# Starting two output tiles of a transformer layer before the norm's root is known

### What is the reference?

```python
def rmsnorm(x, g):
    xf = x.astype(jnp.float32)
    y = xf * lax.rsqrt(jnp.mean(xf * xf, axis=-1, keepdims=True) + EPS)
    return (y * g.astype(jnp.float32)).astype(x.dtype)

def modulate(x, cond, g, w_mod, b_mod):
    mod = jax.nn.silu(cond) @ w_mod + b_mod
    shift, scale, gate = jnp.split(mod[:, None, :], 3, axis=-1)
    return rmsnorm(x, g) * (1 + scale) + shift, gate

def project(x, cond, g, w_mod, b_mod, w_in):
    h, gate = modulate(x, cond, g, w_mod, b_mod)
    return split_proj(h @ w_in), gate
...
        xp, ck, cv, dk, dv = context_layer(xp, c_ctx, ...)
        xs = latent_layer(xs, c, ...)
```

### What does the change do?

For the feature tiles 0 to 3 the first two output tiles now take x times the scale without the root ("u", high and low part). The shift of these tiles rides along as four extra columns of the matmuls for chunk 0 (high and low in `EXTRA` columns), is put aside, and is added where the banks are copied out. When the root is known VectorE multiplies each of the six banks by it. The feature tiles 4 to 7 then enter with finished h. h of the tiles 0 to 3 is made afterwards for the other output tiles, and the third output tile goes feature by feature in the order 4 to 7, 0 to 3, with its weight tile permuted on the host. The loads are reordered: modulation weights, x and projection weights alternate.

```diff
+EXTRA = 4
+U_TILES = KT // 2
+MADE = [4, 5, 0, 6, 1, 7, 2, 3]
+LOWS = [4, 5, 6, 0, 7, 1, 2, 3]
+THIRD = [4, 5, 6, 7, 0, 1, 2, 3]
...
+        def first_bank(n, c):
+            return 3 * n + c
+
+        def first_tokens(n, c):
+
+            at = EXTRA if c == 0 else 0
+            return psum[:, first_bank(n, c), at:at + CH]
+
+        def made(k, i):
+
+            return len(PARTS) * MADE.index(k) + i + 1
+
+        def lowered(k, i):
+
+            return len(PARTS) * LOWS.index(k) + i + 1
+
+        def make_first_high(act, k, i):
+
+            act.wait_ge(signals[0].scaled, made(k, i))
+            if k < U_TILES - 1:
+                act.wait_ge(u_used, k + 1)
+            elif k < U_TILES:
+                act.wait_ge(u_done, 2 * NCH)
+            for cols, cnd in PARTS[i]:
+                last = nc.scalar.activation(h_hi[:, k, cols], first_scaled[MADE.index(k) % 2][:, cols], ACT.Identity,
+                                            bias=mods[:, 0, k, cnd:cnd + 1])
+            last.then_inc(signals[0].h_hi_ready, 1)
...
+            def load_rows(k):
                 if k >= 3:
                     sp.wait_ge(wmod_used, k - 2)
                 sp.dma_start(wmod_sb[:, k % 3], w_mod0[k]).then_inc(wmod_in[k % 3], 16)
-                if k < 2:
-                    load_weights(sp, 0, k)
+
+            def load_first(k):
+                sp.dma_start(xy[:, k], xT[k]).then_inc(x_in[k], 16)
+
+            sp.dma_start(cond_sb, cond).then_inc(cond_in, 16)
+            load_rows(0)
+            sp.dma_start(ident[:, :], ident_c).then_inc(consts_in, 16)
+            load_first(0)
+            sp.dma_start(bmod_sb, b_mod).then_inc(consts_in, 16)
+            sp.dma_start(layer_g[:, :, :], norm_g).then_inc(consts_in, 16)
+            load_weights(sp, 0, 0)
+            load_weights(sp, 0, 1)
+            load_first(1)
+            load_first(2)
+            load_rows(1)
+            load_first(3)
+            load_first(4)
+            load_rows(2)
+            load_first(5)
+            load_first(6)
+            load_first(7)
+            for k in range(3, KT):
+                load_rows(k)
+            sp.wait_ge(signals[0].lo_ready, 3)
+            load_weights(sp, 0, 2)
...
+            def u_high(k, i):
+                act.wait_ge(x_in[k], 16)
+                act.wait_ge(u_scaled, k + 1)
+                for cols, cnd in PARTS[i]:
+                    last = nc.scalar.activation(h_hi[:, k, cols], xy[:, k, cols], ACT.Identity,
+                                                scale=mods[:, 0, KT + k, cnd:cnd + 1])
+                last.then_inc(u_hi_ready, 1)
...
+            act.wait_ge(cond_in, 16)
+            nc.scalar.activation(tanh_c, cond_sb, ACT.Tanh, scale=0.5).then_inc(cond_tanh, 1)
             copy_row(0)
-            high_half(act, 0, 1)
+            high_half(act, 0, 0, (0,))
+            u_high(0, 0)
+            high_half(act, 0, 1, (0,))
+            u_high(0, 1)
+            square(0)
+            square(1)
+            square(2)
             copy_row(1)
+            u_high(1, 0)
+            u_high(1, 1)
+            high_half(act, 0, 0, (1,))
+            high_half(act, 0, 1, (1,))
+            square(3)
+            square(4)
             copy_row(2)
-
-            def copy_rstd(c):
-                act.wait_ge(pro_norm[1], 3 * (c + 1))
-                nc.scalar.copy(first_rstd[:, cols_of(c)], psum[:, RSTD_BANK + c, 0:CH]).then_inc(pro_copied, 1)
-
-            copy_rstd(0)
-            copy_rstd(1)
-            for k in range(KT):
-                for i in range(len(first_parts(k))):
-                    make_high(k, i)
-                    if k == 0 and i == 0:
-                        copy_rstd(2)
-                if k + AHEAD < KT:
-                    copy_row(k + AHEAD)
-                if k == KT - 2:
-                    act.wait_ge(pro_half, 1)
-                    high_half(act, 0, 2, (0,))
+            u_high(2, 0)
+            u_high(2, 1)
+            square(5)
+            square(6)
+            square(7)
+            copy_row(3)
+            u_high(3, 0)
+            u_high(3, 1)
+            copy_row(4)
+            for c in range(NCH):
+                copy_roots(c)
+            make_h(4)
+            copy_row(5)
+            make_h(5)
+            make_h(0)
+            copy_row(6)
+            make_h(6)
+            make_h(1)
+            copy_row(7)
+            act.wait_ge(u_done, 2 * NCH)
+            high_half(act, 0, 2, (0,))
+            make_h(7)
...
+            def project(k, c, n):
 
                 if c == 0 and k % 4 == 0:
-                    pe.wait_ge(s.lo_ready, k // 4 + 1)
-                if k == 0 or c != 1:
-                    pe.wait_ge(s.h_lo_ready, first_count(k, c if k == 0 else c // 2))
-                for n in range(2):
-                    if k == 0 and n == 1:
-                        pe.wait_ge(pro_copied, c + 1)
-                    if k % 4 == 0 and c == 0 and n == 1:
-                        pe.wait_ge(s.lo_ready, 2 + k // 4 + 1)
-                    for w, h in ((w_hi, h_hi), (w_hi, h_lo), (w_lo, h_hi)):
-                        last = nc.tensor.matmul(psum[:, 3 * n + c, 0:CH], w[:, n, k, :], h[:, k, cols_of(c)],
-                                                start=(k == 0 and w is w_hi and h is h_hi),
-                                                stop=(k == KT - 1 and w is w_lo), skip_group_check=True)
-                    if k == KT - 1:
-                        last.then_inc(s.chunk_done, 1)
-                    if (k, c, n) == (KT // 2 - 1, NCH - 1, 1):
-                        last.then_inc(pro_half, 1)
+                    pe.wait_ge(s.lo_ready, 2 * (k // 4) + n + 1)
+                if n == 0 and c < 2:
+                    if k < U_TILES:
+                        pe.wait_ge(u_lo_ready, len(PARTS) * k + c + 1)
+                    else:
+                        pe.wait_ge(s.h_lo_ready, lowered(k, c))
+                if k == U_TILES:
+                    pe.wait_ge(u_rowed, 2 * c + n + 1)
+                at = EXTRA if c == 0 and k < U_TILES else 0
+                cols = slice(EXTRA + c * CH - at, EXTRA + (c + 1) * CH)
+                start = EXTRA - at if c == 0 else 0
+                for w, h in ((w_hi, h_hi_all), (w_hi, h_lo_all), (w_lo, h_hi_all)):
+                    last = nc.tensor.matmul(psum[:, first_bank(n, c), start:start + at + CH], w[:, n, k, :], h[:, k, cols],
+                                            start=(k == 0 and w is w_hi and h is h_hi_all),
+                                            stop=(k in (U_TILES - 1, KT - 1) and w is w_lo), skip_group_check=True)
+                if k == U_TILES - 1:
+                    last.then_inc(u_done, 1)
+                elif k < U_TILES and (c, n) == (NCH - 1, 1):
+                    last.then_inc(u_used, 1)
+                if k == KT - 1:
+                    last.then_inc(s.chunk_done, 1)
...
             pe.wait_ge(cond_ready, 1)
             pe.wait_ge(pro_ones, 1)
+            make_rows(0)
             pe.wait_ge(consts_in, 16 * CONSTS)
-            make_rows(0)
-            sums(0)
             turn_row(0)
-            sums(1)
-            sums(2)
-            make_rows(1)
-            turn_row(1)
-            make_rows(2)
-            for c in range(NCH):
-                spread(c)
             for k in range(KT):
-                project(k, 0)
-                if k + AHEAD < KT:
-                    make_rows(k + AHEAD)
-                project(k, 1)
-                if k + 2 < KT:
-                    turn_row(k + 2)
-                project(k, 2)
+                if k == U_TILES - 1:
+                    for c in range(NCH):
+                        sums(c)
+                project(k, 0, 0)
+                project(k, 0, 1)
+                if 0 < k < KT - 1:
+                    if k == U_TILES:
+                        pe.wait_ge(pro_copied, 3)
+                    make_rows(k + 1)
+                project(k, 1, 0)
+                if k == U_TILES - 1:
+                    spread(0)
+                if 0 < k < KT - 1:
+                    turn_row(k + 1)
+                project(k, 1, 1)
+                if k == U_TILES - 1:
+                    spread(1)
+                project(k, 2, 0)
+                project(k, 2, 1)
+                if k == U_TILES - 1:
+                    spread(2)
+                if k == 0:
+                    make_rows(1)
+                    turn_row(1)
...
+            def u_low(k, i):
+
+                dve.wait_ge(u_hi_ready, len(PARTS) * k + i + 1)
+                for cols, cnd in PARTS[i]:
+                    last = nc.vector.scalar_tensor_tensor(h_lo[:, k, cols], xy[:, k, cols],
+                                                          mods[:, 0, KT + k, cnd:cnd + 1], h_hi[:, k, cols],
+                                                          ALU.mult, ALU.subtract)
+                last.then_inc(u_lo_ready, 1)
...
+            def rows_of(c):
+
+                for n in range(2):
```

(150 more changed lines are left out.)

104 lines of the change are left out of this document (51 added, 53 removed).

### Where does the old version spend its time?

One profiled execution on the slowest core, in us unless ns is written; L12 is line 12 of the kernel. 1 busy time (PEld: TensorE's weight loads), 2 busy tenths in 40 slices (PEclk: granted clock), 3 DMA queues, 4 the chain that ended last, 5 costly groups with the idle time before them and its releaser, 6 DMA issues.

```text
span 1191.5 us, 20192 instructions
## 1 busy us (share of the span) xinstructions
PE 1154.5 (97%) x8098; PEld 1096.8 (92%) x8098; DVE 610.8 (51%) x1392; ACT 442.9 (37%) x1004; POOL 367.5 (31%) x284
## 2 busy tenths in 40 slices
PE   3989999999999999999999999999999999999996
PEld 2789999989999999999999999998999999999996
DVE  4747776765764523252584355675344451334255
ACT  4433455444443111142353345544445211124231
POOL 1023331254352122223452233124434212223342
PEclk9999999999999999999999999999999999999998
DMA  8522232333310112234452110222121111222334
GB/s 348 214 69 98 68 104 79 98 103 100 127 51 20 36 53 89 94 99 149 154 187 68 46 61 23 92 84 70 63 71 37 36 36 36 93 89 80 124 111 159
DMA packets 42860, 110.79 MB, mean 93 GB/s; under 512 B 6032, under 2 KB 21520, under 8 KB 41488
## 3 DMA queue, kind: packets, MB, share of 16 engines
q1 hardware_dynamic: 38736, 105.58, 26.1%
q10 hardware_dynamic: 4032, 3.93, 0.9%
HBM read 99.27 MB, written 10.22 MB: 92 GB/s over the span
## 4 chain that ended last, share of the span: by engine, by line
PE 90%; DVE 1%; issue 0%; DVEq 0%; ACT 0%; ACTq 0%
PE psum L1115 72%; PE psum L1125 5%; PE psum L1144 5%; PE psum L1133 5%; PE psum L1152 1%; PE psum L1161 1%; PE psum L1262 0%; PE psum L1170 0%; DVE slots L1706 0%; DVE xy L1419 0%; PE psum L186 0%; DVE prob L1578 0%; PE psum L1178 0%; PE psum L1253 0%; PE psum L1254 0%
## 5 line engine op out<-in xcount | busy, mean ns | idle before, releaser
L291 POOL TENSOR_TENSOR w_lo<-w_raw,w_hi 128x512 fp32r<-128x512 f32 x144 | 203.9, 1436 | 641.1 <-ACT w_hi L285 636.7
L1115 PE MATMUL psum<-h_hi,w_hi 128*128 128x384 f32 x1680 | 350.7, 343 | 0.5 <-ACT w_hi L285 0.5
L1115 PE MATMUL psum<-h_lo,w_hi 128*128 128x384 f32 x1680 | 350.0, 340 | 0.0
L1115 PE MATMUL psum<-h_hi,w_lo 128*128 128x384 f32 x1680 | 326.8, 335 | 0.0
L1115 PEld LDWEIGHTS psum<-h_hi,w_hi 128*128 128x128 f32 x1680 | 286.6, 188 | 13.6 <-issue 9.4
L1115 PEld LDWEIGHTS psum<-h_hi,w_lo 128*128 128x128 f32 x1680 | 294.7, 188 | 0.0
L1115 PEld LDWEIGHTS psum<-h_lo,w_hi 128*128 128x128 f32 x1680 | 290.1, 188 | 4.1 <-issue 4.0
L285 ACT CAST w_hi<-w_raw 128x512 fp32r<-128x512 f32 x144 | 81.9, 618 | 164.2 <-PE psum L1115 145.1
L1008 ACT ACTIVATE prob<-prob,stat 128x512 f32<-128x512 f32 (+2 forms) x144 | 96.4, 671 | 85.4 <-DVE stat L1578 85.2
L1419 DVE SCALAR_TENSOR_TENSOR xy<-xy,silu 128x1024 f32<-128x1024 f32 x56 | 83.9, 1539 | 2.9 <-DMA xy<-in_w_mod 1.5
L1015 ACT COPY prob<-psum 128x512 f32<-128x512 f32 (+1 forms) x144 | 75.1, 544 | 27.2 <-PE psum L1133 26.7
(11 more groups left out here) (117 smaller groups left out, 1071.2 us busy)
## 6 DMA issues: line engine op xcount, KB each, us to landing
w_raw<-in_w_tiles SPq DMA_DIRECT2D x72, 512.0 KB, 3.3
xy<-in_w_mod SPq DMA_DIRECT2D x32, 512.0 KB, 4.4
table<-in_rpb SPq DMA_DIRECT2D x48, 192.0 KB, 3.4
slots<-in_w_mod SPq DMA_DIRECT2D x8, 1024.0 KB, 6.4
table<-in_w_tiles SPq DMA_DIRECT2D x16, 512.0 KB, 3.6
xy<-in_xT SPq DMA_DIRECT2D x8, 576.0 KB, 7.6
slots<-in_xT SPq DMA_DIRECT2D x8, 384.0 KB, 4.9
x_kept<-xy SPq DMA_DIRECT2D x8, 384.0 KB, 5.3
```

Of the source, the lines that this page charges most:

```text
L291: nc.gpsimd.tensor_tensor(w_lo[:, w % 2, a:b], RAW[raw_at(w)][:, a:b], w_hi[:, w % 2, a:b], ALU.subtract).then_inc(s.lo_ready, 1)
L1115: return nc.tensor.matmul(psum[:, bank, 0:CH], a[:, w % 2, k, :], h[:, k, cols], start=(turn == 0 and k == order[0]), stop=(turn == 2 and ...
```

### How long did it take before?

| | |
|---|---|
| time, median of 3 runs | 1193.64 us (1193.58 to 1193.8) |
| the profiled execution | 1193.46 us, span 1191.5 us |
| TensorE busy | 1154.5 us, 97% |
| VectorE, ScalarE, GpSimd busy | 610.8, 442.9, 367.5 us |
| TensorE on the chain that ended last | 90% |
| TensorE's one long idle time | 19.5 us, until the first modulation weights landed |
| first matmul of the first two output tiles | 34.58 us |
| first matmul of the third output tile | 73.70 us |

### What was predicted before the run?

Up to the third output tile it took TensorE's start at 19.46 us, then its nearly full first two tiles, as the bounds. 4 us lost less 1 gave about +3 us: 1196.6 us, range 1188.5 to 1202.

### Did it help?

Change in run time: +0.88%.

The changed kernel took 1203.72 us, median of 4 runs (1201.82 to 1205.13), beside 1193.61 us (1193.14 to 1193.80) for the kernel before: a ratio of 1.0088, 95% interval 1.0075 to 1.0100. It is slower by 10 us, and 1.7 us above the range. The profiled execution is the fastest of the four, 1201.82 us.

The account below looks back on a forecast made before the run.

Parts of the forecast that it names:

- The direction: Whole kernel: slower at chance 0.52, same 0.21, faster 0.27.
- the one from the start to the end: After the first two tiles: TensorE works almost throughout, so the start's gain or loss reaches the end nearly one for one.
- the first modulation row at about 6 us: Start of the kernel: TensorE can start at about 6 us instead of 19.46, behind one megabyte of rows at 422 GB/s.
- both tiles ready at about 78 us: First two output tiles: both end at about 78 us instead of 73.7.
- the features 5 to 7 come 8, 9 and 10 us apart: Late steps of the first two tiles: 8, 9 and 10 us instead of 4.9, ScalarE copying rows 6 and 7 late.
- 4 us lost up to the third tile: First two output tiles: their later end, about 78 instead of 73.7 us, enters the sum as 4 us lost.
- less 1 that this tile would give back: Third output tile: 13 instead of 13.9 us, as the stretch at clock 0.74 may be shorter; 1 us back.

### Why was the prediction wrong?

The direction was right: slower. The size was not: 1196.6 us was forecast, with 1188.5 to 1202 as the range, and 1203.72 us (ratio 1.0088, 1.0075 to 1.0100) was measured.

**The main cause.** About half of the loss comes from the memory layout of h, and most of it falls far behind the changed stage. The four shift columns make every row of h 4624 instead of 4608 bytes long, and later matmuls that read h run a little slower, where TensorE does little but these: an output tile over two token chunks took 8.43 instead of 8.32 us in the output projection, at the full granted clock (1.00) in both. The unused columns put into the kernel before, without any other part of the change, took it to 1196.90 us (ratio 1.0040). The changed kernel with 64 columns instead of 4, rows of 4864 bytes, took 1198.70 us (ratio 1.0047) instead of 1203.72, and its output tile 8.32 us again. Moving the weights by 256 bytes, moving h by 64 bytes or adding the small tile of 16 bytes cost nothing in the kernel before (ratios 1.0006, 0.9994 and 1.0001).

**The step that failed** is the one from the start to the end: the prediction said that whatever the start gains or loses reaches the end nearly one for one, and so took all that follows as unchanged. What the start lost did reach the end, but the rest of the kernel became slower by itself: TensorE was 3.69 us behind when it began the fourth output tile (91.33 against 87.64), and the last weight split came 8.04 us late (1177.20 against 1169.16). The sum had only the stages that the diff touches; that the same matmuls could take longer because their operand lies differently was no term of it, and no rival. With rows of 4864 bytes, without that loss, the time lay in the range (1198.70 us).

**What was right.** The prediction had the first modulation row at about 6 us: it ran at 6.09. It had both tiles ready at about 78 us instead of 73.7: the third tile started at 78.07. It had the features 5 to 7 come 8, 9 and 10 us apart, because ScalarE copies rows 6 and 7 only behind an h of another tile: the first products of features 4 to 7 ran at 47.35, 54.75, 63.01 and 74.05 us, so 7.4, 8.3 and 11.0 us apart. The cause holds too: with the two copies moved ahead of that h, the wait of TensorE for row copies fell from 7.5 to 1.5 us, and the kernel took 1200.77 us (ratio 1.0067); with the good row length as well, 1196.33 us (1.0029).

**How well the start was sized.** In the profiled execution, nearly right. The forecast was 4 us lost up to the third tile, less 1 that this tile would give back (13 instead of 13.9 us). The third tile took 13.26 us (78.07 to 91.33) instead of 13.94 (73.70 to 87.64), so that of 4.4 us 3.7 were left. But the start varies, and the profiled execution is the fastest, 1.9 us under the median; with the good row length the median excess is 5.6 us (1.0047), which is the start alone. So the start cost 4 to 6 us and not 3.

**Why starting 13 us earlier doesn't win.** Even without the row length and the queued copies the kernel is 0.29% slower. Three things are seen in the traces; what each is worth, in the whole time, is not shown. First, a loop: row k + 1 of the modulation is made only between the products of feature k. With h of the first tiles postponed and nothing queued, VectorE takes the last rows 6.3 us apart, where they are 4.8 and 5.4 in the kernel before, which makes its rows three ahead; making them two ahead gave 4.66 and 5.67 us, but the time stayed (1202.26 us, against 1202.45). Second, VectorE: in the changed kernel it comes to the rotation, the first row of the next stage, at 85.04 us (74.20 before), and in all kernels with the early start the first attention unit began on VectorE 26.7 to 27.7 us after that (33.5 us in the kernel before). In the changed kernel TensorE waits 0.8 us for this unit. So two first tiles that end earlier gain little there if the rotation stays where it is: with h of the first tiles postponed behind feature 7 the third tile began at 75.84 instead of 78.07 us, the rotation at 86.69, and TensorE waited 4.1 us (1202.45 us). Third, the clock: in the changed kernel the granted clock was 0.69 in 20 to 25 and in 70 to 75 us (0.50 is 1.2 GHz throughout, 1.00 is 2.4), and ahead of the second stretch, from 65 to 70 us, TensorE was busy for 1.53 of 5 us. The kernel before has only the second of these (0.74, behind 3.04 busy of 5 us); one kernel with the early start had six. The Trainium skill, "TensorE: Matmul & The Clock Gate", Part 1, says that the throttled state is the default and that activity releases it; the traces agree, as far as the first modulation row took 1.93 us and the next one 1.07.

**What stays open.** Why the length of the rows matters isn't settled, nor why the changed kernel hardly fell further behind where attention's matmuls stand between the products (4.10 us at 118 us, 4.31 at 398): lengths of 4608 and 4864 bytes, both multiples of 256, cost nothing, and 4624, 4672 and 4736 made the kernel fall behind by 4 to 9 us more on its way; other multiples of 256 weren't tried. The three reasons for the remaining 0.29% were not priced one by one, and each try at one shifted the half-clock stretches and the start with it. No kernel here was shown to beat the kernel before.

### What carries over to other kernels?

When a change makes a tile's rows longer that many later matmuls read, count that as a cost of its own: put the columns alone into the old kernel and time it, or round the row up to a length that has been shown to cost nothing. Compare two traces at a landmark that both have, like the same weight split, early and late: a gap that grows where no changed code runs is another cause than the one that opened it. An earlier start of the busiest engine is worth only what the loop behind it can feed, and work moved off that loop must have a free place to go.

### What did the runs show of the hardware?

- The pace of a matmul changed with the distance between the rows of its moving operand, by about 1%: in the output projection eight matmuls of 128 x 384 (fp32r) took 1.387 us with rows of 4608 or 4864 bytes and 1.40 to 1.41 us with 4624, 4672 or 4736, at a granted clock of 1.00. With rows of 4608 bytes a start 64 bytes later cost nothing (1191.63 us); with 4624, four columns at the end cost as much as four in front (ratios 1.0038 and 1.0040).
- At the start of the changed kernel TensorE ran at about half pace although the clock column showed 1.00: most matmuls from 11.9 to 15.0 us took 0.52 us and started 0.32 us apart, the next ones 0.33 to 0.34 and 0.17. From 70.2 to 72.4 us, in the stretch with a granted clock of 0.69, they took 0.52 and started 0.32 apart as well. So the durations told the clock at the start, and the column didn't.
- A VectorE operation on 4 columns that took 0.16 us in the seven other steps of the changed kernel took 1.10 us at 70.33 us and ended at 71.43, when GpSimd's split of a weight tile (70.14 to 71.41) ended. The Trainium skill, "SBUF — State Buffer", section "SBUF: two separate sides", says that a VectorE operation with two SBUF inputs and a GpSimd operation that reads SBUF share a pair of ports, which whichever starts first locks for its whole instruction; this row agrees. In the tight loop of the rows that was 1 us of a step.
